# One block of small matmuls per attention step: values, scores and transposes side by side, the dense pieces of the step behind them

## The chip, the cores and the metric

The kernel runs on one core of a Trainium2 chip. The metric is device time in microseconds (us) of one execution. The engines of the core are PE (TensorE), DVE (VectorE), ACT (ScalarE), POOL (GpSimd) and SP (SyncE, here only a DMA queue). Each engine works through its own instructions in order and waits on semaphores that the others raise.

## The reference, cut to what matters

Two transformer-like blocks follow one another on 16 meta tokens and 512 tokens of width 1024. The change lies in the first block, in its neighbourhood attention: 8 heads of 64, the 512 tokens seen as a grid of 8 rows by 64 columns. A query sees all 8 rows and the 16 grid columns around its own, and the 16 meta tokens.

```python
s_loc = jnp.einsum('bhrcd,bhrikd->bhrcik', qg, k_rows) + bias       # qg is q * 64 ** -0.5
s_loc = jnp.where(in_win[:, None, :], s_loc, -jnp.inf)
s_meta = jnp.einsum('bhrcd,bmhd->bhrcm', qg, km)
p = softmax(concat([s_loc, s_meta]))
og = einsum(p_loc, v_rows) + einsum(p_meta, vm)                      # one row per query and head
```

q, k and v come from one dense product `rmsnorm(h) @ w_in`. Beside the attention stands a gated linear attention (GLA). Both outputs are normalised, concatenated and multiplied by `w_o`; an FFN with a short convolution follows, and then the second block.

## The kernel before

**Dense products.** Weights arrive in units of 128x1024 in a ring of four (`raw`). ACT rounds each (`whi`, L1234), POOL takes the remainder (`wlo`, L449). A product is made of three passes (whi with uhi, whi with ulo, wlo with uhi), all issued at L524 in `product`. A dense tile of the stage looked at here is one unit, cut into four pieces (`piece(x)`, L638): piece x belongs to tile x // 4 and has part r = x % 4, which is 2 blocks x 3 passes x 2 halves = 12 matmuls. From tile 5 on, all these tiles use one PSUM buffer, G[:, 0]. The part r = 3 is issued half by half; DVE copies the first half out as soon as it is done (`evac_columns`, L1962 to L1968) and the next tile's part r = 0 waits for that copy (L658).

**The attention stage.** There are 16 units of attention work, t = 0 to 15: a pair of heads hp = t // 4 and a quarter a = t % 4 of the queries (32 grid columns of keys where a is 0 or 3, called narrow; 48 where a is 1 or 2, called wide). For each:

- S(t), `na_scores`, L793: four rows of the profile, 64x272 (narrow) or 64x400 (wide), written to B4[:, 0:2]. It waits until DVE has read the scores of t - 1 (`na_s`).
- softmax: DVE adds the bias (L2041) and takes the maximum (L2044) in `na_soft`; ACT takes the exponential (L1450) in `na_exp`.
- T(t), `na_transposes`, L810 and L812, written to B4[:, 2:4]. It waits for the exponential (`na_p`) and until the copies of T(t - 1) are done.
- copies out of PSUM to `pt`: ACT for one head (`na_pt_evac`, L1461), DVE for the other (`na_pt_copy`, L2053).
- V(t), `na_values`, L832: it waits for both copies (`na_pt0`, `na_pt1`), and for a = 0 and hp >= 1 also for `na_rb`: ACT's copy `rbs` (L1467) of the factors of the pair before, since both lie in the same PSUM bank.

**The order.** It is written out by hand, in a loop over 18 steps on PE (L855), and in loops of the same 18 steps on ACT (L1477) and DVE (L2083). Step st issues S(st), T(st - 1) and V(st - 2) on PE, with 2 or 3 dense pieces between them (`NA_SHARE`: 3 in the steps 2, 4, 5, 7, 9, 10 and 11, 2 in the other steps up to 13, none from 14 on; pieces 29 to 63). Part r = 3 is in the pieces 31, 35, 39, 43, 47, 51, 55, 59 and 63. After the steps 5, 9 and 13 PE issues `na_factors` (L842) and `values_by_token` (L778, L779), whose results ACT copies in the order `vna` (L1439, L1440), then `rbs` (L1467). After step 12 PE also computes the meta tokens' scores (L878); in step 13 DVE reads them (L2095, behind `na_soft(13)`), and T(12) waits for that (`meta_s_read`). Step 14 has the meta tokens' values (L893), step 16 their turn (L849).

The DVE order of one step is: `na_soft(st)`; the evacuation of the step's first piece, if it is an r = 3; in the steps 1 to 4 `gla_output(st - 1)` (L2026, L2028); in step 13 the meta scores; `na_pt_copy(st - 1)`; the evacuations of the step's other pieces; then `na_divide`, `na_inverse` and so on where due. ACT's is: `na_pt_evac(st - 1)`, `na_exp(st)`, with the rounding of weights (L1234) between them.

```python
            for i in range(4):
                pe.transpose(B4[:, 2, i * P:(i + 1) * P], vT[...], ident[:, :])      # values_by_token, L778
            if a == 0 and hp >= 1:
                pe.wait_ge(s["na_rb"], hp)                                             # na_values, L820
            if st >= 12:
                pe.wait_ge(s["meta_s_read"], 1)                                        # na_transposes, L804
```

Of the kernel before, what the change touches and what calls it, by code (L numbers as in the profile page):

```python
# [80 lines left out]
def na_pieces(st):  # L81

    first = GLA_PIECES + sum(NA_SHARE[:st])
    return list(range(first, first + NA_SHARE[st]))
# [10 lines left out]
def na_window(a):  # L95

    lo, hi = max(0, 16 * (a - 1)), min(GRID_W, 16 * (a + 2))
    return lo, hi - lo
# [43 lines left out]
def build(nc, wstream, ada, hT, vecs, consts, masks, scanm, bias, up, out):  # L142
    ctx = ExitStack()
    with ctx:
# [309 lines left out]
        def _(pe):  # L454
# [46 lines left out]
            def unit_ready(n):  # L501
                pe.wait_ge(s["unit_split"], n + 1)
# [12 lines left out]
            def product(dst, slot, blocks, hi, lo, off, W, first=True, last=True, ready=None, halves=None):  # L515

                nh, hw = norm_halves(W)
                halves = halves or [(x * hw, hw) for x in range(nh)]
                for i, (b, k) in enumerate(blocks):
                    if ready:  # L520
                        ready(b)
                    for j, (w, u) in enumerate(((whi, hi), (whi, lo), (wlo, hi))):
                        for x, (x0, xw) in enumerate(halves):
                            ins = pe.matmul(dst[:, x, 0:xw], w[:, slot, b * P:(b + 1) * P],  # L524
                                            u[:, k, off + x0:off + x0 + xw],
                                            start=(first and i == 0 and j == 0),
                                            stop=(last and i == len(blocks) - 1 and j == 2))
                return ins
# [109 lines left out]
            def piece(x):  # L638

                i, r = x // 4, x % 4  # L640
                n, t = U0["mixed"] + i, T0["mixed"] + i
                def evacuated(j):
                    return T0["mixed"] + j + 1

                before = max([j for j in range(i) if MIXED_BUF[j] == MIXED_BUF[i]], default=-1 if MIXED_BUF[i] else -2)
                dst, blocks = G[:, MIXED_BUF[i]], [(k, k) for k in (2 * r, 2 * r + 1)]
                gate = MIXED[i][0] == "g"
                if r == 0:
                    unit_ready(n)
                    if gate or i == 4:  # L650
                        pe.wait_ge(s["evac_done"], evacuated(before))
                if gate or r in (1, 2):
                    ins = product(dst, n % RING, blocks, uhi, ulo, 0, T,
                                  first=(r == 0), last=(r == 3), halves=None if gate else ROWS4)
                else:
                    for half, (x0, xw) in enumerate(ROWS4):
                        if r == 0 and i > 5:
                            pe.wait_ge(s["columns_half" if half == 0 else "evac_done"], i - 4 if half == 0 else t)  # L658
                        elif r == 0 and i == 5 and half == 0:
                            pe.wait_ge(s["evac_done"], evacuated(before))  # L660
                        ins = product(dst[:, half:half + 1], n % RING, blocks, uhi, ulo, 0, T,
                                      first=(r == 0), last=(r == 3), halves=[(x0, xw)])
                        if r == 3 and half == 0:
                            ins.then_inc(s["piece_half"], 1)
                if r == 3:
                    ins.then_inc(s["unit_used"], 1)
# [101 lines left out]
            def turned_free(st):  # L768

                if st >= 1:  # L770
                    pe.wait_ge(s["na_pt0"], st)
                    pe.wait_ge(s["na_pt1"], st)
# [8 lines left out]
            def na_scores(st):  # L781
                hp, a = st // 4, st % 4
                c0, W = na_window(a)
                if a == 0:
                    pe.wait_ge(s["evac_done"], T0["mixed"] + MIXED.index(("k", hp)) + 1)
                if st >= 1:

                    pe.wait_ge(s["na_s"], st)
                else:
                    pe.wait_ge(s["gln_done"], 4)  # L790
                first = 8 * c0 + (META if a >= 2 else 0)
                for par in range(2):
                    last = pe.matmul(B4[:, par, 0:8 * W + META], qna[par * DH:(par + 1) * DH, hp, META + P * a:META + P * (a + 1)],  # L793
                                     kna[par * DH:(par + 1) * DH, hp, first:first + 8 * W + META], start=True, stop=True)
                last.then_inc(s["na_s_ps"], 1)
# [19 lines left out]
            def na_values(st):  # L815
                hp, a = st // 4, st % 4
                c0, W = na_window(a)
                nb = W // 16
                if a == 0 and hp >= 1:
                    pe.wait_ge(s["na_rb"], hp)  # L820
                if a == 0 and hp >= 2:
                    pe.wait_ge(s["na_div"], hp - 1)
                if st == 0:
                    pe.wait_ge(s["gln_done"], 3)
                pe.wait_ge(s["vna_done"], hp + 1)
                pe.wait_ge(s["na_pt0"], st + 1)
                pe.wait_ge(s["na_pt1"], st + 1)
                for b in range(nb + 1):
                    n, tile = (P, c0 // 16 + b) if b < nb else (META, 4)
                    for par in range(2):  # L830
                        hh = 2 * hp + par
                        last = pe.matmul(G[par * DH:(par + 1) * DH, 1, hp % 2, a * P:(a + 1) * P],  # L832
                                         vna[0:n, tile, hh * DH:(hh + 1) * DH], pt[0:n, st % 2, par, b * P:(b + 1) * P],
                                         start=(b == 0), stop=(b == nb))
                last.then_inc(s["na_o_ps"], 1)
# [18 lines left out]
            values_by_token(0)  # L854
            for st in range(18):  # L855
                ps = na_pieces(st)
                if st < 16:
                    na_scores(st)
                for x in ps[0:1]:
                    piece(x)  # L860
                if 1 <= st <= 16:
                    na_transposes(st - 1)
                for x in ps[1:2]:
                    piece(x)
                if 2 <= st <= 17:
                    na_values(st - 2)
                for x in ps[2:3]:
                    piece(x)
                if st in (5, 9, 13, 17):
                    na_factors((st - 5) // 4)  # L870
                if st in (5, 9, 13):
                    turned_free(st)
                    values_by_token((st - 1) // 4)
                if st == 12:
                    turned_free(st)
                    for par in range(2):
                        for hp in range(4):
                            last = pe.matmul(B4[0:META, 2 + par, hp * META:(hp + 1) * META],  # L878
                                             qna[par * DH:(par + 1) * DH, hp, 0:META],
                                             kna[par * DH:(par + 1) * DH, hp, 0:META], start=True, stop=True)  # L880
                    last.then_inc(s["meta_s_ps"], 1)
                if st == 13:
                    pe.wait_ge(s["meta_e"], 1)
                    for hh in range(NA_H):
                        last = pe.transpose(B4[0:META, 3, P + hh * META:P + (hh + 1) * META],
                                            msc[:, hh * META:(hh + 1) * META], ident[0:META, 0:META])
                    last.then_inc(s["meta_t_ps"], 1)
                if st == 14:
                    pe.wait_ge(s["meta_pt"], 1)
                    pe.wait_ge(s["evac_done"], T0["w_o"])  # L890
                    for hh in range(NA_H):
                        i = 4 * (hh % 2) + hh // 2
                        last = pe.matmul(G[0:META, 0, 0, hh * DH:(hh + 1) * DH], mpt[:, i * META:(i + 1) * META],  # L893
                                         vna[0:META, 4, hh * DH:(hh + 1) * DH], start=True, stop=True)
                    last.then_inc(s["meta_o_ps"], 1)
                if st == 16:
                    meta_turn()
# [275 lines left out]
            for st in range(19):  # L1173
                ps = gate_pieces(st)
# [16 lines left out]
            for i in range(8):  # L1191
# [7 lines left out]
                for ct in range(2):  # L1199
                    x = 2 * i + ct  # L1200
# [1418 lines left out]
```

## Time and profile before

| what | value |
|---|---|
| median of 3 runs | 1457.31 us (1456.74 to 1458.31) |
| the profiled execution, its own time | 1459.5 us |
| its span, first to last instruction | 1457.7 us |
| mean granted clock of TensorE | 0.995 |
| PE busy | 1432.8 us, 98% |
| DVE, ACT, POOL busy | 809.8, 557.7, 536.4 us |
| DMA | 154.75 MB, mean 106 GB/s |
| S(0) starts, S(14) starts, V(15) starts | 144.80, 240.52, 251.13 us |

A row of the timeline gives start, duration (us), engine, line, operation, output <- inputs and how many instructions are merged; in brackets the idle time of the engine before it and who ended it. A matmul's duration overlaps the next one's start: the pitch from start to start is the cost, not the duration. A row "x4" with 0.73 is four matmuls from the first start to the last end.

### The profile page before, as it was taken

Reading aid. Unit: us, or ns where it says so; the run is one execution under the profiler, and the core shown is the slowest. Engines: PE = TensorE matmul, PEld = TensorE weight load, DVE = VectorE, ACT = ScalarE, POOL = GpSimd, SP = SyncE. Lnnn points to the kernel's source line nnn. Section 1 sums busy time; section 2 is a strip of 40 time slices with the busy share of each in tenths; the row PEclk is TensorE's granted clock in tenths of the full one; section 3 lists DMA queues with packets and bytes.
Section 4 is the critical chain, followed back from the end, with each engine's and each line's share of the span. In section 5 each row is a group of like instructions: output and inputs, shape, how many; then the busy total and the mean of one; then the engine's idle time right before and its main releaser. Section 6 shows DMA issues by size and latency. Waiting matters only on the chain.

```text
span 1457.7 us, 21138 instructions
## 1 busy us (share of the span) xinstructions
PE 1432.8 (98%) x8882; PEld 1236.0 (85%) x8882; DVE 809.8 (56%) x1167; ACT 557.7 (38%) x879; POOL 536.4 (37%) x227
## 2 busy tenths in 40 slices
PE   8999999999999999999999999999999999999997
PEld 8988887999999999889788767678888888888887
DVE  6932656247666667455799689863453343432023
ACT  6532444453233223232522474455344332333221
POOL 1421221314444433543344333224434444544541
PEclk9999999999999999999999999999999999999999
DMA  7210220213322325776223212112323233322332
GB/s 253 88 59 30 72 86 30 73 44 102 102 87 90 100 88 183 295 272 217 87 89 103 76 69 82 64 44 88 101 73 130 101 130 121 126 91 98 104 113 87
DMA packets 44829, 154.75 MB, mean 106 GB/s; under 512 B 4992, under 2 KB 7808, under 8 KB 44736
## 3 DMA queue, kind: packets, MB, share of 16 engines
q1 hardware_dynamic: 44080, 150.79, 30.0%
q10 hardware_dynamic: 656, 2.62, 0.6%
q8 instruction: 70, 1.15, 0.3%
q14 instruction: 23, 0.19, 0.0%
HBM read 151.17 MB, written 2.10 MB: 105 GB/s over the span
## 4 chain that ended last, share of the span: by engine, by line
PE 90%; DVE 7%; ACT 2%; issue 1%; DMA 0%; SPq 0%; DVEq 0%; ACTq 0%
PE G L524 80%; PE G L832 1%; DVE scb L2325 1%; DVE small L2323 1%; PE B L793 1%; PE G L740 1%; PE B L1118 1%; PE B L1142 1%; PE B L1090 1%; DVE G L1812 1%; PE B L810 0%; PE G L1129 0%; PE G L733 0%; PE B L494 0%; PE B L524 0%
## 5 line engine op out<-in xcount | busy, mean ns | idle before, releaser
L449 POOL TENSOR_TENSOR wlo<-raw,whi 128x1024 fp32r<-128x1024 f32 x222 | 535.9, 2416 | 898.3 <-ACT whi L1234 898.2
L1234 ACT ACTIVATE whi<-raw 128x1024 fp32r<-128x1024 f32 x225 | 237.4, 1055 | 277.5 <-DMA raw<-wstream 167.2
L524 PE MATMUL G<-xhi,whi 128*128 128x512 f32 (+1 forms) x692 | 274.0, 396 | 2.0 <-DVE xlo L1820 1.8
L524 PE MATMUL G<-xhi,wlo 128*128 128x512 f32 (+1 forms) x692 | 268.0, 387 | 0.0
L524 PE MATMUL G<-xlo,whi 128*128 128x512 f32 (+1 forms) x692 | 267.6, 387 | 0.0
L524 PE MATMUL G<-uhi,whi 128*128 128x258 f32 (+3 forms) x1200 | 258.8, 289 | 4.0 <-DVE kgl L1878 1.0
L524 PE MATMUL G<-uhi,wlo 128*128 128x258 f32 (+3 forms) x1200 | 251.6, 283 | 0.0
L524 PE MATMUL G<-ulo,whi 128*128 128x258 f32 (+3 forms) x1200 | 250.9, 283 | 0.0
L524 PEld LDWEIGHTS G<-uhi,whi 128*128 128x128 f32 x1200 | 190.1, 190 | 16.4 <-issue 13.7
L524 PEld LDWEIGHTS G<-uhi,wlo 128*128 128x128 f32 x1200 | 189.8, 190 | 0.0
L524 PEld LDWEIGHTS G<-ulo,whi 128*128 128x128 f32 x1200 | 189.5, 190 | 0.0
L524 PEld LDWEIGHTS G<-xhi,whi 128*128 128x128 f32 x692 | 130.3, 188 | 44.7 <-issue 15.0
L524 PEld LDWEIGHTS G<-xhi,wlo 128*128 128x128 f32 x692 | 130.3, 188 | 27.0
L524 PEld LDWEIGHTS G<-xlo,whi 128*128 128x128 f32 x692 | 130.4, 188 | 24.8
L524 PE MATMUL G<-yhi,whi 128*128 128x512 f32 (+1 forms) x396 | 145.3, 367 | 0.0
L524 PE MATMUL G<-yhi,wlo 128*128 128x512 f32 (+1 forms) x396 | 144.8, 366 | 0.0
L524 PE MATMUL G<-ylo,whi 128*128 128x512 f32 (+1 forms) x396 | 144.7, 366 | 0.0
L2198 DVE TENSOR_TENSOR yf<-tv,tg 128x512 f32<-128x512 f32 x22 | 27.7, 1260 | 130.5 <-ACT tg L1322 130.5
L524 PEld LDWEIGHTS G<-yhi,wlo 128*128 128x128 f32 x396 | 74.7, 189 | 12.1
L524 PEld LDWEIGHTS G<-ylo,whi 128*128 128x128 f32 x396 | 74.7, 189 | 12.0
L524 PEld LDWEIGHTS G<-yhi,whi 128*128 128x128 f32 x396 | 74.7, 189 | 11.9
L2297 DVE SCALAR_TENSOR_TENSOR B<-z,vec,B 128x512 f32<-128x512 f32 x116 | 80.0, 753 | 1.1
(351 smaller groups left out, 1678.4 us busy)
## 6 DMA issues: line engine op xcount, KB each, us to landing
raw<-wstream SPq DMA_DIRECT2D x225, 512.0 KB, 3.3
ada_in<-ada SPq DMA_DIRECT2D x40, 512.0 KB, 5.7
ada_late<-ada SPq DMA_DIRECT2D x8, 512.0 KB, 3.7
h<-hT SPq DMA_DIRECT2D x8, 264.0 KB, 3.2
out<-res SPq DMA_DIRECT2D x8, 256.0 KB, 2.2
biasn<-bias SPq DMA_DIRECT2D x2, 960.0 KB, 8.2
biasn<-bias ACTq DMA_DIRECT2D x2, 960.0 KB, 4.8
scan_keep<-scanm SPq DMA_DIRECT2D x1, 528.0 KB, 7.3
```

What stands on the lines that cost most here:

```text
L449: pool.tensor_tensor(wlo[:, i, :], raw[:, i, :], whi[:, i, :].bitcast(F32), ALU.subtract)\
L524: ins = pe.matmul(dst[:, x, 0:xw], w[:, slot, b * P:(b + 1) * P], u[:, k, off + x0:off + x0 + xw], start=(first and i == 0 and j == 0), st ...
L740: last = pe.matmul(G[:, 1, par, hp * P + x * CHUNK:hp * P + x * CHUNK + cn], S[par * DK:(par + 1) * DK, d, c, hp, :], qdec[par * DK:(par + ...
L793: last = pe.matmul(B4[:, par, 0:8 * W + META], qna[par * DH:(par + 1) * DH, hp, META + P * a:META + P * (a + 1)], kna[par * DH:(par + 1) * ...
L832: last = pe.matmul(G[par * DH:(par + 1) * DH, 1, hp % 2, a * P:(a + 1) * P], vna[0:n, tile, hh * DH:(hh + 1) * DH], pt[0:n, st % 2, par, b ...
L1090: pe.matmul(B4[:, e % 4, 0:P * (b + 1)], qi2[par * 64:(par + 1) * 64, j // 2, P * b:P * (b + 1)], ki2[par * 64:(par + 1) * 64, 0:P * (b + ...
L1118: last = pe.matmul(B4[:, par, 0:P * (b + 1)], q2[par * 64:(par + 1) * 64, m, P * b:P * (b + 1)], k2[par * 64:(par + 1) * 64, m, 0:P * (b + ...
L1142: last = pe.matmul(B4[par * 64:(par + 1) * 64, 2 + b % 2, m * P:(m + 1) * P], v2[:, c, hh * 64:(hh + 1) * 64], pt2[r % 2][:, par, c * P:(c ...
L1234: act.activation(whi[:, m % RING, :], raw[:, m % RING, :], ACT.Copy).then_inc(s["unit_hi"], 1)
L1812: dve.scalar_tensor_tensor(normed_bank(i)[:, 0:w], h[:, k, META + c0:META + c0 + w], gain, B4[:, 2, c0:c0 + w], ALU.mult, ALU.mult).then_i ...
L2198: dve.tensor_tensor(y, value, tg[:, x, :], ALU.mult).then_inc(s["yf_done"], 1)
L2297: dve.scalar_tensor_tensor(B4[:, j, :], z, w, B4[:, j, :], ALU.mult, ALU.add).then_inc(s["tap_done"], 1)
```

## The change

Within a step PE now issues V(st - 2), then S(st), then T(st - 1), and then all the pieces of the step. The loops of DVE and ACT are not changed, nor are the number of instructions, the semaphores, or what stands behind the pieces of a step (factors, values by token, the meta tokens' work).

```diff
             for st in range(18):
                 ps = na_pieces(st)
+                if 2 <= st <= 17:
+                    na_values(st - 2)
                 if st < 16:
                     na_scores(st)
-                for x in ps[0:1]:
-                    piece(x)
                 if 1 <= st <= 16:
                     na_transposes(st - 1)
-                for x in ps[1:2]:
-                    piece(x)
-                if 2 <= st <= 17:
-                    na_values(st - 2)
-                for x in ps[2:3]:
+                for x in ps:
                     piece(x)
                 if st in (5, 9, 13, 17):
                     na_factors((st - 5) // 4)
```

## Rows read from the trace of the kernel before

**Rows 1.** The page: busy time, and the chain that ended last, by line.
```profile
PE 1432.8 (98%) x8882; PEld 1236.0 (85%) x8882; DVE 809.8 (56%) x1167; ACT 557.7 (38%) x879; POOL 536.4 (37%) x227
...
PE G L524 80%; PE G L832 1%; DVE scb L2325 1%; DVE small L2323 1%; PE B L793 1%; PE G L740 1%; PE B L1118 1%; PE B L1142 1%; PE B L1090 1%; DVE G L1812 1%; PE B L810 0%; PE G L1129 0%; PE G L733 0%; PE B L494 0%; PE B L524 0%
```

**Rows 2.** Windows: stretch, length, busy by engine, granted clock, DMA share, GB/s.
```profile
144.80:240.52 95.72, 93.17 (x786) 77.97 (x786) 54.81 (x91) 37.47 (x90) 21.42 (x9) 1.00 0.21 70
240.52:251.66 11.14, 9.80 (x105) 6.60 (x102) 9.57 (x17) 8.42 (x22) 0.00 (x0) 1.00 0.04 13
251.66:255.07 3.41, 3.41 (x22) 3.18 (x20) 2.37 (x4) 0.88 (x2) 0.00 (x0) 0.60 0.01 2
```

**Rows 3.** Timeline of PE in step 3: scores, dense, transposes, dense, values, scores.
```profile
161.27 0.28 PE L524 MATMUL G<-uhi,wlo 128*128 128x256 f32 x1
161.48 0.73 PE L793 MATMUL B<-kna,qna 64*128 64x272 f32 x4
162.13 0.39 PE L524 MATMUL G<-uhi,whi 128*128 128x272 f32 x1
162.36 0.28 PE L524 MATMUL G<-ulo,whi 128*128 128x272 f32 x1
...
163.67 0.49 PE L810 MATMUL B<-ident,sc 128*128 128x128 f32 x3
...
164.46 0.49 PE L524 MATMUL G<-uhi,whi 128*128 128x272 f32 x2
...
166.10 1.24 PE L832 MATMUL G<-pt,vna 128*64 128x128 f32 x16
167.27 0.50 PE L793 MATMUL B<-kna,qna 64*128 64x272 f32 x2
```

**Rows 4.** Timeline of all engines around the first copy for V(0).
```profile
151.22 2.39 POOL L449 TENSOR_TENSOR wlo<-raw,whi 128x1024 fp32r<-128x1024 f32 x1 [10.69 <-ACT whi L1234]
...
152.52 1.65 DVE L2026 SCALAR_TENSOR_TENSOR oT<-oT,vec,grs 128x528 f32<-128x528 f32 x1
...
153.99 0.94 PE L793 MATMUL B<-kna,qna 64*128 64x400 f32 x4
...
154.83 0.55 DVE L2053 COPY pt<-B 128x384 f32<-128x384 f32 x1
```

**Rows 5.** Timeline of PE where two tiles already follow directly (pieces 27, 28).
```profile
136.71 0.39 PE L524 MATMUL G<-uhi,whi 128*128 128x272 f32 x1
...
138.66 0.36 PE L524 MATMUL G<-uhi,whi 128*128 128x272 f32 x1 [0.23 <-DVE vT L1965]
```

**Rows 6.** Timeline at the start of step 6: PE and ACT.
```profile
182.79 0.94 PE L793 MATMUL B<-kna,qna 64*128 64x400 f32 x4
...
183.55 0.57 ACT L1467 ACTIVATE rbs<-G 128x512 f32<-128x512 f32 x1
```

**Rows 7.** Timeline of PE: S(12), S(13) and T(12).
```profile
226.45 0.73 PE L793 MATMUL B<-kna,qna 64*128 64x272 f32 x4 [0.71 <-DVE kna L1968]
...
232.47 0.94 PE L793 MATMUL B<-kna,qna 64*128 64x400 f32 x4
...
235.91 0.41 PE L810 MATMUL B<-ident,sc 128*128 128x128 f32 x2 [0.83 <-DVE msc L2095]
```

**Rows 8.** Timeline of the steps without pieces, 14 to 17.
```profile
240.52 0.94 PE L793 MATMUL B<-kna,qna 64*128 64x400 f32 x4
...
241.43 0.57 ACT L1467 ACTIVATE rbs<-G 128x512 f32<-128x512 f32 x1
...
243.44 0.68 DVE L2053 COPY pt<-B 128x512 f32<-128x512 f32 x1
...
244.71 0.73 PE L793 MATMUL B<-kna,qna 64*128 64x272 f32 x4
...
250.45 0.54 DVE L2053 COPY pt<-B 128x384 f32<-128x384 f32 x1
...
251.13 0.66 PE L832 MATMUL G<-pt,vna 128*64 128x128 f32 x8 [0.89 <-DVE pt L2053]
```

## The prediction, made blind

> **What bounds the kernel now.** I read the page first: PE is busy for 98% of the span, and 80% of the chain that ended last is dense matmuls of L524 [rows 1]. So a microsecond in which PE stands still is a microsecond of the span, and there is no other stage that could give it back: nothing behind the attention waits for a clock time, everything behind it waits for PE. Then I read the stage by windows. From S(0) to S(14) PE is busy for 93.17 of 95.72 us at the full clock; in the steps without pieces it stands still for 1.34 of 11.14 us, and then comes one stretch of 3.41 us with a granted clock of 0.60 (a mean: for most of it TensorE ran at the lower of its two levels, 1.2 instead of 2.4 GHz) [rows 2]. Last I read the timeline row by row, to see what a small group between dense pieces costs and what the pieces hide.
>
> In the text below S, T and V are the scores, transposes and values of one attention unit, and piece numbers are those of the kernel.
>
> **What the change takes away: changes of kind on PE.** Within a dense run the pitch is 0.12 us: eleven matmuls from 162.36 to 163.67, 1.31 us [rows 3]. The last dense matmul before S(3) stands for 0.21 us (161.27 to 161.48), 0.09 more. The first dense one behind S(3) stands for 0.23, 0.11 more. From there to T(2) it is 1.54 us, which is twelve matmuls at 0.12 plus that 0.11: going into the transposes costs nothing. Nor do I see more than 0.08 when they end. So a group that works on half of the array (S and V, 64 rows or 64 columns) costs some 0.20 us, one of full width (T) none.
> The Trainium skill, page TensorEngine Tiling (Key Properties), says that a change of the tiling mode drains the engine; this trace agrees, with 0.09 to 0.11 us a side. That sentence speaks for the change and gives its whole gain.
> A step with 3 pieces has S and V apart now: 0.40 us. In the new order it has one entry, 0.10, and about 0.06 for T behind S: 0.16. That is 0.25 less, seven times: 1.75 us. A step with 2 pieces already has V next to the following S, and gains 0.05, seven times: 0.35 us. **Gain: 2.1 us.** Bounds 1.6 and 2.6.
> One stall goes too: S(12) stood 0.71 us for the evacuation of k3, whose last piece was just before it [rows 7]; now V(10), 1.17 us as V(1) (166.10 to 167.27 in [rows 3]), stands between them. **Gain: 0.7 us.** Bounds 0.5 and 0.7.
>
> **What it uncovers.** The pieces between the small groups were the cover for the work of DVE and ACT. I take each wait of the moved instructions in turn. When DVE or ACT releases PE I add 0.14 us, as from the end of the copy at 250.99 to V(15) at 251.13 [rows 8].
>
> *V(0), first in step 2.* DVE's copy for it runs from 154.83 to 155.38, behind a gla_output of which one instruction took 1.65 us while POOL worked on `wlo` [rows 4]. DVE's work up to there doesn't depend on the moved instructions: it follows the scores of step 1, whose place is the same, and piece 31 had to wait for the same row of DVE. So V(0) starts not before 155.5, where PE would be free at about 154.0 (S(2) in [rows 4]). Before, S(2), two pieces and T(1) stood between. **Loss 1.4 us**; 0.5 if that one instruction took what its neighbour of the same size does (0.9 less), 1.6 at most.
> The Trainium skill, page SBUF — State Buffer (SBUF: two separate sides), says that VectorE and GpSimd share a port pair which one of them holds for a whole instruction. The trace shows the 1.65 us inside POOL's 2.39 us; by that rule the loss stays with either order, as POOL's work is triggered by ACT at the same time.
>
> *Two tiles next to each other.* Part r = 0 of a tile goes to the bank that DVE has still to empty. The trace has this once: piece 27 starts at 136.71 and piece 28 at 138.66, 1.95 us later, where 1.46 + 0.11 would do: a stall of 0.38 [rows 5]. T or V stood between 31|32, 39|40, 47|48, 51|52 and 55|56 and now nothing does. 31|32 and 51|52 had T there and PE waited already, for DVE was in `na_soft`; the first stays as it is, the second gains 0.3 at most (T now stands earlier, the piece ends at nearly the same time). 39|40, 47|48, 55|56 had V (0.95 to 1.17) and no stall: 0.4, 0.45 (k has one more small copy) and 0.4, and for 39|40 some 0.3 on top, as in step 4 a gla_output and the copy stand before it on DVE. **Loss 1.9 us**; bounds 0.8 and 2.6.
>
> *V(4) and V(8), first in the steps 6 and 10.* They wait for `rbs`, which ACT copies behind `vna`, and both come from what PE did just before. In step 6 PE was free for the next group at 182.79 and `rbs` ended at 184.12 [rows 6]; with the release, V(4) would start 1.5 us later than PE is free. Before, S(6), a piece, T(5) and a piece were ahead of V(4). The same in step 10. **Loss 3.0 us**; bounds 2.6 and 3.4.
>
> *T(12).* It waits until DVE has read the meta scores, which comes behind `na_soft(13)`. S(13) started at 232.47, T(12) at 235.91: 3.44 us, in which PE had S(13) and a piece and still stood 0.83 [rows 7]. The 3.44 us stay, the piece goes behind: PE stands for 3.44 - 0.87 = 2.57. **Loss 1.7 us**; bounds 1.4 and 2.
>
> *The values by token in step 13* need the evacuation of piece 63. V(11) stood between and doesn't now: 63 to 2.4 us later, of which piece and factors cover 1.95. **Loss 0.4 us**; bounds 0 and 0.6.
>
> *The steps without pieces.* Here PE has nothing to hide behind in either order, and the order decides. Take the time at which the meta transposes end, 240.52 before, as zero. Before: S(14) at 0, S(15) at 4.19 (244.71) and V(15) at 10.61. Now V(12) comes first and waits for `rbs`, which ended at 242.00, so 1.48 + 0.14 = 1.6; V(12) takes 0.95: S(14) at 2.6. V(13) comes before S(15) and waits for DVE's copy, which is queued behind `na_soft(14)`: it started 2.92 us behind S(14) and took 0.68 [rows 8], with the release 3.74. Then V(13), 1.17, and S(15) at 2.6 + 3.74 + 1.17 = 7.5. From S(15) on DVE is the chain in both orders (soft, copy for V(14), the meta tokens, the GLA remainders, copy for V(15)): 6.42 us [rows 8]. **Loss 3.3 us**; bounds 2.7 and 3.6. What waits for V(15) is the factors, the division, the norm and with it `w_o`: all of it shifts.
>
> **The sum.** +1.4 +1.9 +3.0 +1.7 +0.4 +3.3 = 11.7 lost, 2.1 + 0.7 = 2.8 gained: **+8.9 us**. The profiled execution has a span of 1457.7 and a time of 1459.5; the median of the runs is 1457.3. On the span the sum gives 1466.6, on the median 1466.2, which I forecast as 1466. With all bounds low it is 0.5 + 0.8 + 2.6 + 1.4 + 0 + 2.7 - 2.6 - 0.7 = +4.7, with all high 1.6 + 2.6 + 3.4 + 2 + 0.6 + 3.6 - 1.6 - 0.5 = +11.7.
>
> **The rivals.**
> *The lower clock.* PE stands more in the last steps than before, and before that its clock fell once there [rows 2]. If it falls once more, 3.41 us of PE work take twice as long, up to 1.7 us: about 1468; twice, 1469.5. For it: the stretch from V(12) to V(15) has about 3 us more standing. Against it: the steps 13 and 14 before had stalls of 0.83 and the clock held.
> *The covers hold* and only the changes of kind count: 1457.3 - 2.8 = 1454.5, faster. For it: DVE is busy for 54.81 of 95.72 us, ACT for 37.47 [rows 2], so they have room on average. It decides if each released group finds its copy done, which needs DVE and ACT to be 1 to 3 us earlier at eight places; against it, they start from PE's own instructions, which don't come earlier. It would also need the drain to be dearer than 0.2 us: from some 0.8 us a change on, the gain would outweigh the loss.
> *Half of the losses*: DVE's copy is done earlier in the steps 2 and 4 and tiles follow each other freely. What is forced (V(4), V(8), T(12), the last steps) is 8.0, less 2.8: +5.2, 1462.5. "No change" would need more than half of the forced ones to go, for which I see no row.
>
> **How the numbers follow.** The sum as it stands, within its bounds: 0.66. With a further stretch at the lower clock: 0.2. Half of the losses: 0.07, of which 0.02 come as low as no change. Covers hold: 0.04. The rest, 0.03, is no change by causes that I don't see. The range 1461.5 to 1470 takes in the bounds, and the second case for one stretch. This kernel's measurement can tell about 0.2%, 2.9 us, from no change. Slower by more than 0.2%: 0.91. Within: 0.05. Faster: 0.04.
>
> **What the profile of the changed kernel would show.** V(4), V(8) and V(12) with idle time ended by ACT `rbs` L1467, about 1.5 us each; V(0) ended by DVE `pt` L2053, 1.4 us; T(12) with 2.6 us ended by DVE `msc` L2095; V(13) and V(14) ended by `pt` L2053, 1 and 2.4 us; dense pieces (first matmul of 40, 48, 52, 56) ended by DVE L1965, 0.4 to 0.8 us; no idle time before S(12). V(15) at about 260 instead of 251.13, and from there on the same distances to the end. I am wrong if S(6) starts about when it did, if the steps with 3 pieces got shorter by much more than 0.25 us, or if the time comes back behind the attention.

## The result, and the profile after

| | median, us | lowest to highest | runs |
|---|---|---|---|
| before | 1457.31 | 1456.15 to 1458.31 | 5 |
| changed | 1471.84 | 1470.28 to 1474.90 | 5 |

The ratio is 1.0100, with a 95% interval of 1.0087 to 1.0113: the change costs 14.5 us. The forecast was 1466, +8.9 us, slower with a chance of 0.91. The direction was right, and the time lies 1.8 us above the upper end of the range.

The page of the changed kernel, first part: PE is busy for as long as before, in a longer span [rows 1].

```profile
PE 1434.7 (98%) x8882; PEld 1236.7 (84%) x8882; DVE 812.0 (55%) x1167; ACT 558.2 (38%) x879; POOL 535.5 (36%) x227
```

The waits of PE in the attention stage of the changed kernel: who waited for whom, total us, times, longest.

```profile
PE G L832 <- ACT rbs L1463: 4.1, 3, 1.5
PE G L832 <- DVE pt L2049: 3.4, 3, 1.5
PE G L524 <- DVE vT L1961: 3.1, 2, 2.6
PE B L810 <- DVE msc L2091: 2.5, 1, 2.5
PE G L524 <- DVE qna L1961: 0.8, 2, 0.6
PE B L778 <- DVE vT L1964: 0.4, 1, 0.4
PE G L524 <- DVE kna L1961: 0.3, 1, 0.3
```

Before, these were 0.9 for `pt`, 0.8 for `msc`, 0.5 each for `vT` and `qna`, none for `rbs`, and two that are gone now: 0.7 in front of S(12) [rows 7] and 0.3 in front of T(13), for `mpt`. That is 3.7 us in all. The rows above sum to 14.6, so PE stands for 10.9 us more in waits.

The second part doesn't show as waiting. Windows of the changed kernel, cut where the granted clock changes, with the columns of [rows 2]; the last line is the kernel before:

```profile
157.05:160.47 3.42, 3.42 (x15) 2.17 (x14) 2.16 (x3) 0.75 (x2) 0.00 (x0) 0.50 0.00 0
252.63:262.87 10.24, 9.70 (x56) 6.35 (x52) 5.47 (x7) 4.87 (x12) 0.00 (x0) 0.50 0.00 0
252.32:255.74 3.42, 3.42 (x18) 3.42 (x17) 1.71 (x3) 1.23 (x2) 0.00 (x0) 0.50 0.01 2
```

TensorE ran at its lower level (1.2 GHz) for 3.4 us from S(2) on, just behind V(0), and for 10.24 us from S(14) on, just behind V(12). I call this a slow stretch. Before there was one in the stage, of 3.4 us; the window of [rows 2] begins 0.7 us too early for it, and so it shows 0.60 as a mean. The chain through the end stage, timeline of PE of the changed kernel; the rows of before are [rows 8]:

```profile
251.19 1.02 PE L832 MATMUL G<-pt,vna 128*64 128x128 f32 x12 [1.47 <-ACT rbs L1463]
252.14 1.27 PE L793 MATMUL B<-kna,qna 64*128 64x400 f32 x4
...
255.24 1.88 PE L889 MATMUL G<-vna,mpt 16*16 16x64 f32 x16
257.06 2.17 PE L832 MATMUL G<-pt,vna 128*64 128x128 f32 x16
259.16 1.28 PE L793 MATMUL B<-kna,qna 64*128 64x272 f32 x4
...
263.21 1.24 PE L832 MATMUL G<-pt,vna 128*64 128x128 f32 x16 [0.88 <-DVE pt L2049]
...
266.63 1.02 PE L832 MATMUL G<-pt,vna 128*64 128x128 f32 x12 [1.03 <-DVE pt L2049]
```

V(13) and V(14) are the same 16 matmuls; at the lower clock they take 2.17 us, at the full one 1.24. V(15) starts 15.5 us later than before (251.13). Of this the profiled execution gives back 3.2 by the end of the span (1470.0 against 1457.7): before, the last steps' factors and dense blocks ran in the slow stretch of [rows 2], here they don't, and the execution of before had one more slow stretch, from 938.4 to 941.8 us.

That last part is chance, so I read the executions of all experiments together. Each gives a span and a mean granted clock; I call 2 x (1 - clock) x span its *low time*, the time at the lower level (the clock is given to three digits, so it is good to 1.5 us). Part of it has nothing to do with the change: in the profiled execution of before, 3.4 us lie at 10 us and 3.9 at the end of the span. Over the 68 executions of the kernel before in the experiments, span grows by 0.46 us per us of low time (0.38, 0.43 and 0.56 in the three groups). "At equal clock" below means the mean of span less 0.42 x low time, against the same for the kernel before (1450.5). The factor is uncertain: with 0.5 the changed kernel would be 0.7 us nearer to before, with 0.36 (what the ten executions of e2 give) 0.5 us further off. For the changed kernel: low time 23.5 us in the median execution against 11.6, or 21.8 against 12.7 in the mean, which is worth 4 to 5 us, and +10.6 us at equal clock.

### The profile page after: what moved, and what is told of

Same layout as the page of the kernel before. It is cut to its first block, busy times and chain, and to the rows that moved or that the text cites. A ratio compares the mean times of both kernels' runs of the same rounds, so it can differ in the third digit from the quotient of the medians.

```text
span 1470.0 us, 21138 instructions
## 1 busy us (share of the span) xinstructions
PE 1434.7 (98%) x8882; PEld 1236.7 (84%) x8882; DVE 812.0 (55%) x1167; ACT 558.2 (38%) x879; POOL 535.5 (36%) x227
## 4 chain that ended last, share of the span: by engine, by line
PE 88%; DVE 7%; issue 2%; ACT 2%; DMA 1%; SPq 0%; DVEq 0%; ACTq 0%
PE G L524 78%; PE G L832 1%; DVE scb L2321 1%; DMA raw<-wstream 1%; DVE small L2319 1%; PE B L793 1%; PE B L810 1%; PE G L740 1%; PE B L1114 1%; PE B L1138 1%; PE B L1086 1%; DVE G L1808 1%; PE G L1125 0%; PE G L733 0%; PE B L494 0%
## 5 line engine op out<-in xcount | busy, mean ns | idle before, releaser
L524 PEld LDWEIGHTS G<-uhi,whi 128*128 128x128 f32 x1200 | 189.6, 190 | 13.2 <-issue 10.3
```

## The experiments

Times are medians; each was run next to the kernel before (in the first group 1456.69, in the second 1457.87, in the third 1456.88 us).

**e1: the old order in the end stage.**

```diff
-                if 2 <= st <= 17:
+                if 2 <= st <= 13:
                     na_values(st - 2)
...
                     na_transposes(st - 1)
+                if st >= 14:
+                    na_values(st - 2)
```

> The changed kernel with the steps 14 to 17 (no dense pieces) back in the order before: scores, transposes, values; the steps 0 to 13 stay changed. Theory A (the waits of V(12), V(13), V(14) and V(15), plus TensorE at its lower clock from 251.9 to 262.2): the stretch from the meta transposes (249.4) to V(15) falls from 17.3 us towards the 10.9 of before; total about 6 us under the changed kernel, 1466. Rival B (the lower clock there comes from the stalls of step 13 and stays): only the 3.3 us of the waits come back, 1468.5. Rival C (the end stage is bound by DVE and ACT in either order): under 1 us, 1471.

1466.71 us (ratio 1.0070, interval 1.0044 to 1.0097), low time 14.6, at equal clock 2.7 faster than the changed kernel. V(15) starts 10.6 us behind the meta transposes, as before, where the changed kernel needs 16.9. Windows of e1 (cut some 0.8 us early, so that 0.6 is the mean of a full and a low part), the stretch behind the wait of piece 40, the one behind the wait of T(12), and the end stage:

```profile
176.10:179.60 3.50, 2.53 (x11) 2.56 (x12) 1.73 (x6) 0.00 (x0) 0.00 (x0) 0.61 0.28 114
244.30:247.90 3.60, 3.60 (x23) 3.58 (x21) 0.66 (x2) 2.85 (x7) 1.79 (x1) 0.62 0.03 5
251.00:266.00 15.00, 13.66 (x140) 10.19 (x137) 11.98 (x20) 9.65 (x24) 0.00 (x0) 1.00 0.06 23
```

The end stage keeps the full clock with the old order, although step 13 has its 2.5 us of waiting as in the changed kernel; behind that wait and behind the one of piece 40 there is a slow stretch in this execution. A is borne out, B only as far as each long wait can have a slow stretch of its own.

**e2: the new order in the end stage only.**

```diff
+                if st >= 14:
+                    na_values(st - 2)
                 if st < 16:
                     na_scores(st)
...
-                if 2 <= st <= 17:
+                if 2 <= st <= 13:
                     na_values(st - 2)
```

> The kernel before with only the steps 14 to 17 in the new order (values, scores, transposes). Theory A: waits of 3.3 us, and 0 to 3 us for one or two more stretches of 3.4 us at the lower clock: 1460.6 to 1463.5, likeliest 1462. Rival B (the lower clock comes from step 13 in the changed kernel): 1460.6, clock as before. Rival C (bound by DVE and ACT in either order): 1457 to 1458.

1463.44 us (1.0044, 1.0028 to 1.0061), with single runs from 1457.64 to 1469.94. Low time 23.4: the whole surplus of the changed kernel, from four steps of 18. At equal clock it is 1.8 us slower than before. In its profiled execution the slow stretch holds for the whole end stage:

```profile
144.00:241.50 97.50, 93.54 (x788) 78.07 (x785) 54.79 (x91) 39.10 (x95) 21.41 (x9) 1.00 0.20 70
241.50:265.50 24.00, 22.53 (x127) 16.23 (x128) 12.11 (x20) 8.72 (x21) 0.00 (x0) 0.51 0.00 1
```

B and C fall: nothing in step 13 was changed here. But the slow stretch doesn't come in every execution: the fastest of the ten has a low time of 8.7 us, the slowest 38.2.

**e3: gla_output later on DVE.**

```diff
-                if 1 <= st <= 4:
-                    gla_output(st - 1)
...
                 if st in (4, 8, 12, 16):
                     na_inverse(st // 4 - 1)
+                if 1 <= st <= 4:
+                    gla_output(st - 1)
```

> The changed kernel with DVE's gla_output of the steps 1 to 4 put at the end of its step, behind the copy for the values and the evacuations. Theory A (DVE work that shares time with POOL, 1.64 and 2.77 us in the place of 0.7, holds the copies that V(0) and piece 40 wait for; the stall at V(0) brings the lower clock in step 2): V(0) waits under 0.3 us instead of 1.46, piece 40 under 0.6 instead of 2.56, no lower clock in step 2 (1.3 us): about 4.5 us under the changed kernel, 1467.5. Rival B (these instructions wait for something else, and the next one in DVE's queue inherits the wait): the stalls stay, 1471 to 1472. Rival C (the delayed GLA output is late for the end stage): time comes back in the steps 14 to 16, total 1470 or more.

1468.55 us (1.0081, 1.0055 to 1.0108), low time 26.4, at equal clock 5.1 faster than the changed kernel. First the changed kernel, all engines, around V(0) and around piece 40:

```profile
152.81 1.64 DVE L2022 SCALAR_TENSOR_TENSOR oT<-oT,vec,grs 128x528 f32<-128x528 f32 x1
...
155.12 0.55 DVE L2049 COPY pt<-B 128x384 f32<-128x384 f32 x1
...
155.81 1.02 PE L832 MATMUL G<-pt,vna 128*64 128x128 f32 x12 [1.46 <-DVE pt L2049]
...
174.37 2.46 POOL L449 TENSOR_TENSOR wlo<-raw,whi 128x1024 fp32r<-128x1024 f32 x1 [9.30 <-ACT whi L1230]
...
174.63 2.77 DVE L2024 TENSOR_TENSOR oT<-oT,sg 128x528 f32<-128x528 f32 x1
...
177.32 0.55 DVE L2049 COPY pt<-B 128x384 f32<-128x384 f32 x1
...
178.62 0.36 PE L524 MATMUL G<-uhi,whi 128*128 128x272 f32 x1 [2.56 <-DVE vT L1961]
```

A multiplication that takes 0.71 us elsewhere took 2.77 and ended 0.57 us behind POOL's instruction (177.40 against 176.83); behind it in DVE's queue stood the copy for V(3) and the evacuation that piece 40 needs. The waits of PE in e3, same view as above:

```profile
PE G L832 <- ACT rbs L1463: 4.1, 3, 1.5
PE B L810 <- DVE msc L2089: 2.5, 1, 2.5
PE G L832 <- DVE pt L2049: 1.1, 2, 0.9
PE G L524 <- DVE qna L1961: 0.8, 2, 0.6
PE G L524 <- DVE vT L1961: 0.8, 2, 0.6
```

The wait of V(0) is gone, `vT` fell by 2.3. Theory A holds for the waits, and step 2 keeps the full clock. The median stayed 1 us above its 1467.5, as the low time of the end stage was there in full: 20.5 us from 250.07 on in the profiled execution. The delayed GLA output was not late for anything (C).

**e4 and f1: PE kept at work in its waits.** Both add matmuls whose result nobody reads, to a PSUM bank that is free at that time.

```diff
+            def stay(dst, n):
+                for _i in range(n):
+                    pe.matmul(dst, ones[:, 0:P], vec[:, 0:256], start=True, stop=True)
...
+                if st in (2, 14, 15, 16, 17):
+                    stay(..., {2: 3, 14: 3, 15: 2, 16: 5, 17: 2}[st])       # e4: 10, 8, 8, 16, 8
                 if 2 <= st <= 17:
                     na_values(st - 2)
```

> The changed kernel with matmuls that nobody reads in front of V(0) (10), V(12), V(13), V(15) (8 each) and V(14) (16), 128x256, about 1 us for 8, written to a free PSUM bank: PE is busy in place of waiting, all else is the same. Theory A (the lower clock follows from PE's standing in those waits): no lower clock in step 2 and in the steps 14 to 16, the waits stay: step 2 gets 1.3 us shorter, the end stage 2 to 3, total about 1468. Rival B (the lower clock has nothing to do with them): the stretches at the lower clock stay and the fillers cost time: 1472 to 1475.

e4 took 1486.18 us (1.0208, 1.0187 to 1.0228). I had priced the fillers by the pitch of the dense products, whose operands are f32r in the program. These are plain f32, and the timeline of e4 shows what that costs:

```profile
251.92 3.72 PE L858 MATMUL G<-vec,ones 128*128 128x256 f32 x16
255.57 1.02 PE L832 MATMUL G<-pt,vna 128*64 128x128 f32 x12
```

Eight matmuls (16 in the records) took 3.65 us, 0.46 each, instead of 0.12. They ran far beyond the waits. Low time was 17.8; the time itself tells nothing about the theories. f1 has them sized by this:

> The changed kernel with unread matmuls again in front of the waits, now sized by what e4 showed (0.44 us for one 128x256 of plain f32): 3 before V(0), 3 before V(12), 2 before V(13), 5 before V(14), 2 before V(15), so that they end about when the wait ends. Theory A (the lower clock follows from PE's standing): time at the lower clock falls from some 24 us in an execution to the 12 of the kernel before, worth 0.42 us each: 1466 to 1468 against 1472, with less spread. Rival B (the clock falls for another reason, or fillers of this size don't count as work): 1471 to 1474, low time as in the changed kernel.

1472.23 us (1.0097, 1.0081 to 1.0113), low time 17.6. The windows of f1 behind piece 40, behind T(12), and the end stage:

```profile
178.70:185.60 6.90, 6.90 (x36) 4.72 (x36) 2.20 (x5) 0.49 (x1) 0.00 (x0) 0.56 0.01 2
246.90:250.50 3.60, 3.42 (x19) 3.41 (x20) 1.07 (x3) 2.85 (x7) 1.35 (x1) 0.63 0.02 5
254.00:271.00 17.00, 17.00 (x147) 12.23 (x144) 10.99 (x19) 9.03 (x23) 0.00 (x0) 1.00 0.06 21
```

Where I filled the waits the clock stays full; behind the two long waits that I left, of 2.56 and 2.50 us, it is low. So the low time moved the way that A said, but only half as far: by 6 us in the median (3.4 in the mean) and not to the 12 of before. At equal clock f1 is 1.8 us slower than the changed kernel, which I put down to the fillers, and the total is B's number: f1 alone decides nothing. Two unfilled waits blur it, so I repeated it on e2, which has only the end stage.

**g1: e2 with the waits of the end stage filled** (3, 2, 5 and 2 matmuls before V(12) to V(15)).

> e2 (the kernel before with the new order in the steps 14 to 17 alone) and small unread matmuls in its waits: 3 before V(12), 2 before V(13), 5 before V(14), 2 before V(15). e2 had 23.4 us at the lower clock in a median execution, the kernel before 11.6, and at equal clock e2 was 1.7 us slower. Theory A (the lower clock of the end stage follows from PE's standing there): low time back to about 12 us and runs that agree better, at the price of the fillers, 1 to 2 us: 1460 to 1462 against 1463.4, spread under 5 us where e2 had 12. Rival B: low time and spread as e2, 1464 to 1466.

1460.92 us (1.0023, 1.0012 to 1.0033), against 1463.44 of e2. Low time 11.7 instead of 23.4, and ten runs within 3.9 us instead of 12.3. At equal clock it is 2.3 slower than e2, which I put down to the fillers. The window over its end stage, and in the timeline the fillers before V(12), which begin when the meta transposes end, and V(15):

```profile
240.00:267.00 27.00, 26.18 (x216) 20.81 (x214) 16.01 (x26) 13.17 (x29) 0.28 (x1) 1.00 0.04 13
```

```profile
240.44 1.56 PE L858 MATMUL G<-vec,ones 128*128 128x256 f32 x6
...
255.28 1.02 PE L832 MATMUL G<-pt,vna 128*64 128x128 f32 x12
```

With PE busy for 26.18 of 27 us the clock is full. The low time falls by 11 us in the mean, far more than the executions vary by (my estimate of the 95% interval: 5 to 17). The time falls by 2.4 us in the mean (0.2 to 4.7), so useless work was probably faster here than waiting. That settles the lower clock of the end stage: where it comes, it follows from how little PE has to do in the new order's waits.

**f2 and f3: the other waits undone one after the other.** f2 has gla_output late (e3), the old end stage (e1), and in the steps 6 and 10 the values behind the transposes, still ahead of all pieces. f3 puts piece 62 back in front of T(12).

```diff
+                late = st in (6, 10) or st >= 14
+                if 2 <= st and not late:
                     na_values(st - 2)
                 if st < 16:
                     na_scores(st)
+                if st == 13:                      # f3 only
+                    piece(ps.pop(0))
                 if 1 <= st <= 16:
                     na_transposes(st - 1)
+                if late:
+                    na_values(st - 2)
```

> The changed kernel with three of its parts undone together: gla_output late on DVE (as e3), the old order in the steps 14 to 17 (as e1), and in the steps 6 and 10 the values behind scores and transposes, still with all pieces at the end. Theory A (additive waits): e1 took 2.7 us off besides the clock, e3 5.1, the two waits for rbs 1.3 each: 10.4 off the changed kernel's 10.5 at equal clock, so 1 to 2 us above before with the forced wait of T(12) as the rest: 1458 to 1459.5. Rival B (waits are passed on, the time comes up elsewhere): 1462 or more.

> f2 with piece 62 between the scores and T(12) in step 13, as before the change. Theory A: the idle time in front of T(12) falls from 2.5 to about 0.9 us and the kernel is 1.5 us faster than f2: 1457. Rival B (T(12) is not on the path, or the values by token and the end stage take it back): as f2.

f2: 1460.14 us (1.0012, 1.0001 to 1.0023), at equal clock 1.5 above before, where 1 to 2 was expected; its median is 0.6 above the expected range, beside a kernel before that ran 1.2 slower in this group than in the first. f3: 1458.68 (1.0003, 0.9993 to 1.0013), 0.1 above before at equal clock. T(12) in f2, then in f3:

```profile
238.19 0.66 PE L810 MATMUL B<-ident,sc 128*128 128x128 f32 x2 [2.50 <-DVE msc L2092]
```

```profile
237.53 0.41 PE L810 MATMUL B<-ident,sc 128*128 128x128 f32 x2 [0.84 <-DVE msc L2094]
```

1.66 us of waiting less, 1.4 us of time less at equal clock (my estimate of the interval: 0.6 to 2.2), 1.5 in the medians. So this wait is paid in full, within that error, and nothing shows that it is passed on. And in f2 the two transposes behind the wait stand for 0.66 in place of 0.41: a slow stretch again.

**f4, g2, f5: grouping only where the waits are covered.** f4 groups the steps 2, 3, 5, 8, 11 and 12 as the change does; step 9 is values, scores, piece, transposes, pieces (piece 51 is an r = 3); all others are as before; gla_output is late.

```diff
+                grouped = st in (2, 3, 5, 8, 9, 11, 12)
+                if grouped:
+                    na_values(st - 2)
                 if st < 16:
                     na_scores(st)
+                if not grouped or st == 9:
+                    for x in ps[0:1]:
+                        piece(x)
+                    ps = ps[1:]
                 if 1 <= st <= 16:
                     na_transposes(st - 1)
+                if not grouped:
+                    for x in ps[0:1]:
+                        piece(x)
+                    ps = ps[1:]
+                    if st >= 2:
+                        na_values(st - 2)
                 for x in ps:
                     piece(x)
```

> Only steps whose waits are covered are grouped: values, scores, transposes, pieces in 2, 3, 5, 8, 11 and 12; values, scores, piece, transposes, pieces in 9; all others as before the change; gla_output late on DVE. Theory A: four steps with 3 pieces give 0.2 to 0.25 us each, S(12) loses its 0.71 us of idle time: 1.6 us faster than before, 1455, spread as before. Rival B (the grouping itself gives nothing): 0.7 us faster at most. Rival C (any grouping brings the lower clock): slower than before.

1455.38 us, ratio 0.9985 (0.9976 to 0.9993), low time 11.6: faster than both kernels, by 2.2 to 2.5 us than before. At equal clock it is 1.4 faster, where 1.6 was expected; the rest is a low time that in the mean was 3 us lower than that of the kernel before beside it (10.3 against 13.3). The start of step 12 in f4, where before S(12) stood for 0.71 us [rows 7]:

```profile
225.60 1.24 PE L832 MATMUL G<-pt,vna 128*64 128x128 f32 x16
226.77 0.73 PE L793 MATMUL B<-kna,qna 64*128 64x272 f32 x4
```

g2 is f4 with gla_output in its old place; f5 is the kernel before with nothing but the later gla_output.

> f4 without the later gla_output: only PE's order differs from the kernel before (grouped steps 2, 3, 5, 8, 9, 11, 12). Theory A: V(0) waits 1.46 us again and the lower clock may follow in step 2; the rest of f4's gain stays: 1.5 us slower than f4, 1457, equal to before within 1 us. Rival B (the place of gla_output doesn't matter here): as f4, 1455.4.

> The kernel before with only gla_output later on DVE, PE's order as before. Theory A (in the old order pieces cover these instructions): no change, within 1 us of before, so that f4's gain is the order's. Rival B: f4's gain comes from here, 1455 to 1456.

g2: 1457.81 us (0.9999, 0.9989 to 1.0009). f5: 1456.66 (0.9999, 0.9989 to 1.0008). Each alone gives nothing that can be told from zero, together they give 0.15%: the grouping needs DVE's copies early, and early copies have no value while pieces cover them. The timeline of g2 shows V(0) waiting again, and a slow stretch follows from 156.30 on:

```profile
155.27 1.02 PE L832 MATMUL G<-pt,vna 128*64 128x128 f32 x12 [1.46 <-DVE pt L2060]
```

f4 ran in another group than g2 and f5, so the difference is best taken at equal clock: f4 is 1.2 us faster than g2 and 1.3 faster than f5 (my estimate of the intervals: 0.2 to 2.3 and 0.2 to 2.5).

## Why the prediction was right and wrong

Point by point, the forecast's term and what the profile of the changed kernel shows.

- **Changes of kind, -2.1.** Step 5, V(3) to the factors: 187.18 - 180.24 = 6.94 us; before, S(5) to the factors, 7.18. 0.24 for a step with 3 pieces, as forecast (0.25). f4 has four such steps. I read no other step for this, but for step 3, with 2 pieces: 5.75 us in place of 5.79.
- **S(12), -0.7.** No wait there any more: right.
- **V(0), +1.4.** 1.46, ended by `pt`: right. One reading behind it was not: the 1.65 us of the gla_output did not lie inside POOL's 2.39, they ended 0.56 behind it (154.17 against 153.61 [rows 4]). The 2.77 us of e3's section end 0.57 behind POOL's. In both places DVE's instruction ends as if it had done most of its own 0.7 us only when POOL was through.
- **Tiles next to each other, +1.9.** This is the first step that failed, in size: 3.2 us were measured, outside my bounds of 0.8 and 2.6. 47|48 and 55|56 cost 0.3 and 0.2 (forecast 0.45 and 0.4), 51|52 and 31|32 0.06 and 0.05 more than before (0.3 and 0), but 39|40 cost 2.56 where I had 0.7. I had named the contention of DVE and POOL for V(0) and not asked where it would fall when the order moves: POOL's work is triggered by ACT, and what it meets on DVE changes with every shift. e3, which takes gla_output out of the way, leaves 0.22 of the 2.56.
- **V(4) and V(8), +3.0.** 1.31 each: 2.6, as my low bound.
- **T(12), +1.7.** 2.50 less 0.83 of before: 1.7, right. Undone in f3.
- **Values by token, +0.4.** 0.37: right.
- **The end stage, +3.3.** 1.8 (e2) to 2.7 (e1) at equal clock; with a factor of 0.5 for the low time these would be 1.2 and 2.2. In g1, at the full clock, V(15) starts 14.8 us behind the meta transposes (240.44 to 255.28) against 10.6 before: 4.2 more, fillers included. So my 3.3 is neither confirmed nor refuted. V(12) waited 1.47 as forecast; I had V(13) and V(14) with 1 and 2.4, and they had none and 0.88, partly as PE's own work was slower there.

The sum of the measured waits, with 2.2 for the end stage and the gains as forecast, 1.5 + 3.2 + 2.6 + 1.7 + 0.4 + 2.2 - 2.8 = 8.8, is close to the forecast's 8.9 since two errors cancel; that it agrees is luck. At equal clock the difference is 10.6, with about 1 us of doubt either way.

Half of that gap lies in how a wait is read. The idle time that the profile prints begins at the modelled end of the matmul before, and [rows 5] prints 0.23 where the pitch gives a stall of 0.38. The changed kernel has seven new waits for the one that it lost, so some 0.9 us more are lost than printed. The straight count agrees: from S(0) to the end of the meta transposes it takes 104.64 us (145.08 to 251.19 less the 1.47 of waiting) against 95.72, 8.9 more. The slow stretch behind V(0) makes 1.6 of these (V(0) to the first dense matmul took 3.97 us, the same instructions in step 6 2.67, and 0.3 were lost in the dense matmuls behind it). The other 7.3 stand against 5.6 in my sum, which is the forecast without the end stage. What is left of the gap is within the doubt on the end stage.

- **The lower clock** was my second case: "if it falls once more", +1.7, chance 0.2, and for two stretches 1469.5. This is the step that failed. My sum put it at nothing. It was not a rival but part of the likeliest case, and larger: 12 us more at the lower clock in a median execution (9 in the mean), worth 4 to 5 us, most of the 5.6 by which the forecast was short. I argued that stalls of 0.83 before had left the clock alone, and took that as a guide for steps in which by my own sum PE would wait for 1 to 2.4 us at a time, with nothing but small groups between. e2 and g1 show that the four steps alone make it.

The rivals on the other side fell: the covers did not hold at any of the places that I had named, except that S(12) was freed.

## What to carry to other kernels

Putting small dependent groups side by side saves the engine's change of mode (0.24 us in a step with 3 pieces here) and takes away the cover of everything that they wait for; go through the waits of each moved group and group only where the producer is done, which turned +14.5 us into -2.2 (interval -3.5 to -1.0). Where the moved group stands first behind its producer, it pays the producer's whole chain on the other engines. Where the engine's clock can fall behind a wait, price the wait above its length: here 11 us of waits brought 4 to 5 us more, and in e2 a spread between executions of 12 us where the kernel before had 5 to 7.

## What the runs showed of the hardware that I had not expected

- The kernel with four reordered steps (e2) varied from 1457.64 to 1469.94 us between executions, in step with the mean granted clock (0.997 to 0.987). In the profiled executions slow stretches came behind some waits and not behind the same wait elsewhere: with V(0)'s 1.46 to 1.50 us in the changed kernel and g2, not in e1; with the 2.56 us of piece 40 in e1, e4 and f1, not in the changed kernel; with the 2.50 us of T(12) in e1, e3, f1 and f2, not in the changed kernel and e4; with V(15)'s 0.89 us in the kernel before and f3, not in f4 and f5. What decides it was not settled.
- One us at the lower level cost about half a us of span: 0.46 over 68 executions of the kernel before, 0.36 over the ten of e2. The rounding of the clock to three digits flattens such a slope, so 0.46 can't be told from 0.5.
- A plain f32 matmul of 128x256 took 0.46 us, one of the dense products, f32r, 0.12.
- A DVE multiplication of two SBUF operands took 2.77 us instead of 0.71 beside POOL's 2.46, and ended 0.57 us behind POOL's. The gla_output instruction before V(0), also with two SBUF operands, took 1.64 instead of 0.76. The Trainium skill, page SBUF — State Buffer (SBUF: two separate sides), says that of the two engines the one which comes second is blocked for the other's whole instruction; the 2.77 us agree with it.
